# Attention block: VectorE's low half of each weight quarter taken one softmax step later

## The edit

`SPLIT_AT` maps a step to the tile and quarter that it takes. ScalarE keeps its place for the high half. VectorE looks up step t - 1 in place of step t, so that it takes the low half at the end of steps 2 to 5, 9 to 12, 17 to 20 and 25 to 28.

```diff
             for t in range(STEPS + 2):
                 if t < STEPS:
                     mask(t)
                 if 1 <= t <= STEPS:
                     normalise(t - 1)
                 if t >= 2:
                     output(t - 2)
-                if t in SPLIT_AT:
-                    split_dense_low(nc, m, dve, *SPLIT_AT[t])
+                if t - 1 in SPLIT_AT:
+                    split_dense_low(nc, m, dve, *SPLIT_AT[t - 1])
```

## The program it belongs to

```python
# q (1, 1024, 16 heads, 64), k and v (1, 1024, 2 heads, 64); chunks of 64, window of 3 chunks
logits = einsum(q, k) * 64 ** -0.5 + bias            # -inf outside the window
m = maximum(max(logits), sink)
p = exp(logits - m)
probs = p / (sum(p) + exp(sink - m))
o = einsum(probs, v)
...
proj = u @ w_in                                      # float32 weights
```

## The kernel as it stood

| | |
|---|---|
| time, median of 3 runs | 2004.98 us (2002.21 to 2007.64) |
| the profiled execution | span 2006.3 us |
| TensorE matmul busy | 1834.1 us, 91% |
| VectorE busy | 1433.6 us, 71% |
| ScalarE busy | 1071.1 us, 53% |
| TensorE busy from 150 to 170 us (steps with products) | 16.56 us of 20, granted clock 1.00 |
| TensorE busy from 230 to 250 us | 18.94 us of 20, granted clock 1.00 |
| TensorE busy from 260 to 280 us (steps without products) | 13.54 us of 20, granted clock 0.67 |

### Its profile

One profiled execution on the slowest core, in us unless ns is written; L12 is line 12 of the kernel. 1 busy time (PEld: TensorE's weight loads), 2 busy tenths in 40 slices (PEclk: granted clock), 3 DMA queues, 4 the chain that ended last, 5 costly groups with the idle time before them and its releaser, 6 DMA issues. The chain is left out here.

```text
span 2006.3 us, 35312 instructions
## 1 busy us (share of the span) xinstructions
PE 1834.1 (91%) x14136; PEld 1043.3 (52%) x14136; DVE 1433.6 (71%) x1790; ACT 1071.1 (53%) x1310; POOL 358.4 (18%) x230
## 2 busy tenths in 40 slices
PE   4988869999978999989999999579999999999965
PEld 1655554444447999974444445434444444444432
DVE  5455555777776666736575768779999988888938
ACT  3455553355343333324333411278888888888934
POOL 0000000111101112110000000014444444444400
PEclk9999979999999999999999999689999999999988
DMA  8500007573444312106132321389999999999935
GB/s 319 101 22 22 1 1 283 189 252 126 173 114 121 88 50 71 29 2 202 53 105 57 111 74 74 137 328 396 404 404 414 409 397 402 390 394 387 363 133 204
DMA packets 161716, 391.32 MB, mean 195 GB/s; under 512 B 25371, under 2 KB 102804, under 8 KB 132910
## 3 DMA queue, kind: packets, MB, share of 16 engines
q1 hardware_dynamic: 146574, 357.87, 49.4%
q0 software_dynamic: 15008, 31.56, 4.2%
HBM read 361.68 MB, written 48.68 MB: 205 GB/s over the span
## 5 line engine op out<-in xcount | busy, mean ns | idle before, releaser
L2281 PE MATMUL ps<-w_gate_up_split,gathered_t 128*128 128x512 f16 x1728 | 388.5, 382 | 8.9 <-ACT gathered_t L2355 5.1
L2447 DVE SCALAR_TENSOR_TENSOR w_gate_up_split<-w_staged,w_gate_up_split 128x2048 f16<-128x2048 f32 x144 | 328.0, 2288 | 58.3 <-ACT w_gate_up_split L2346 56.8
L2346 ACT ACTIVATE w_gate_up_split<-w_staged 128x2048 f16<-128x2048 f32 x144 | 274.6, 1908 | 48.7 <-PE ps L2281 14.5
L2281 PEld LDWEIGHTS ps<-w_gate_up_split,gathered_t 128*128 128x128 f16 x1728 | 167.8, 98 | 209.1 <-ACT gathered_t L2355 10.5
L219 PE MATMUL ps<-u_transposed,w_gates_split 128*128 128x512 f16 x1152 | 254.7, 383 | 5.8 <-PEq L144 3.0
L825 PE MATMUL ps<-u_transposed,w_dense_split 128*128 128x512 f16 x1152 | 250.5, 379 | 1.7 <-DVE w_dense_split L190 0.9
L2308 PE MATMUL ps<-w_down_split,hidden_t 128*128 128x512 f16 x864 | 195.8, 384 | 7.8 <-ACT hidden_t L2392 4.4
L219 PEld LDWEIGHTS ps<-u_transposed,w_gates_split 128*128 128x128 f16 x1152 | 113.3, 99 | 146.9 <-issue 14.8
L825 PEld LDWEIGHTS ps<-u_transposed,w_dense_split 128*128 128x128 f16 x1152 | 111.9, 98 | 142.3 <-issue 7.1
L2447 DVE SCALAR_TENSOR_TENSOR w_down_split<-w_staged,w_down_split 128x2048 f16<-128x2048 f32 x72 | 164.2, 2287 | 20.1 <-ACT w_down_split L2346 19.9
L2346 ACT ACTIVATE w_down_split<-w_staged 128x2048 f16<-128x2048 f32 x72 | 137.2, 1908 | 45.4 <-DMA w_staged<-in_w_down 23.0
(11 more groups left out here) (359 smaller groups left out, 3003.6 us busy)
## 6 DMA issues: line engine op xcount, KB each, us to landing
w_staged<-in_w_gate SPq DMA_DIRECT2D x72, 1024.0 KB, 11.8
w_staged<-in_w_up SPq DMA_DIRECT2D x72, 1024.0 KB
w_staged<-in_w_down SPq DMA_DIRECT2D x72, 1024.0 KB, 11.7
w_dense_ring<-in_w_in SPq DMA_DIRECT2D x17, 1024.0 KB, 7.6
w_ada_ring<-in_w_ada SPq DMA_DIRECT2D x8, 2048.0 KB
w_gates_ring<-in_w_in SPq DMA_DIRECT2D x24, 512.0 KB, 6.4
qkv_scratch<-delta_output POOLq DMA_DIRECT2D x20, 512.0 KB, 3.8
attention_output<-qkv_scratch SPq DMA_DIRECT2D x8, 1024.0 KB, 6.1
```

The lines of the kernel that those rows point to most:

```text
L2281: last = pe.matmul(ps[:, GU[s] + j, :], xt[:, s, xp, k, :], w16[:, j, wp, k, :], start=(k == 0 and t == 0), stop=(k == KC - 1 and t == 2))
L2346: nc.scalar.activation(split(kind, 0, int(q)), staged(m, kind, int(q)), ACT.Identity, scale=W_SCALE).then_inc(hi_ok[kind + q], 1)
L2447: nc.vector.scalar_tensor_tensor(split(kind, 1, int(q)), staged(m, kind, int(q)), W_SCALE, split(kind, 0, int(q)), ALU.mult, ALU.subtract) ...
```

## On the chip

Run time went down by 1.4%.

The kernel takes 1974.78 us with the change (median of 4 runs, 1973.80 to 1976.84) against 2003.83 us before (median of 4, 2002.21 to 2007.64): a ratio of 0.9856, 95% interval 0.9842 to 0.9870. That is 29 us less where 20 were forecast, and outside the range of 1979 to 1991.

A forecast was written before the change was run, and what follows sets the result against it. The prediction took TensorE as the longest engine in attention steps with projection products, held up by waits for the masking. Gains of 15.6 + 5, about 20 us, were to bring 2005.0 to 1985 us, range 1979 to 1991.

The forecast's parts named there:

- The twelve steps with products: Attention steps with a quarter and projection products: TensorE should run at the pace of 5.88 us, 12 steps by 1.3, 15.6 us.
- The last stretch, where steps have no products: Last four quarters, attention steps without products: 5 us in all, between 2 and 12, with low clock expected for part.
- Steps at 4.14 us leave TensorE idle a quarter of the time: Last four quarters' steps: about 3 us of TensorE work each; at the low clock an estimated 6.5 us, gain only 0.6 each.
- The upper bound for this stretch, 12 us: Last four quarters: a step took 7.16 us with a quarter, 4.14 without, so up to 3.0 each, 12 us.
- The rest of the kernel: Outside these steps nothing else moves: later weight loads are wanted several steps on, and the gain reaches the end whole.
- The rival, that VectorE's own chain is the limit: Attention steps: masking, normalisation and output copy limit; 0.69 us added 16 times, no wait won back, 2016 us; slower, chance 0.02.

## Afterwards

### Why the forecast of 20 us came out as 29

The main cause of the gain is the one that was forecast. VectorE no longer stops its own queue for a half that ScalarE makes in the same step, so the masking is in time and TensorE no longer waits for it. Before, VectorE waited 58.2 us in 16 waits for these halves and TensorE 19.0 us in 16 waits for the masking; after, both rows are gone. The larger part of what the forecast missed is TensorE's clock, as it took 5 us where its own sum at the full clock gave 12: in the last steps, which gave 14.25 of the 29.9 us gained in the stage, the waits had also brought it down to half, and without them it stayed full. The main cause was shown from the other side: with VectorE's order left alone and ScalarE's half taken one step earlier, the kernel took 1975.65 us, against 1974.78 with the change.

*The twelve steps with products, forecast 15.6 us.* Right. They fell from 6.94 and 7.42 us to 5.88, 15.7 us in all; with these twelve alone changed the kernel took 1987.71 us in place of 2002.80.

*The last stretch, where steps have no products, forecast 5 us.* Wrong in size: it gave 14.25, as the six starts of scores took 24.86 us in place of 39.11. With these four quarters alone changed the kernel took 1990.64 us. The step that failed was "Steps at 4.14 us leave TensorE idle a quarter of the time, so I expect the low clock for part of this stretch". TensorE was indeed idle three tenths of the time (busy 28.5 of the 41 us from 232 to 273), but the granted clock was 1.00 in all of it. TensorE's clock had fallen to 0.50 (1.2 GHz) right behind a stretch in which it was busy 2.57 of 5 us; after the change it was busy 3.83, 3.58 and 2.97 of 5 us in the stretches from the same step on, and kept 1.00 (2.4 GHz). The forecast took the low clock for a property of the stretch that the change would inherit, while it was a result of the waits that the change removed.

*The upper bound for this stretch, 12 us, which is four steps with a quarter by 3.0.* Too low as well. The four gave 10.2, but the bound forgot the two steps behind them, which had no wait for ScalarE's half: they took 6.73 and 5.58 us before, and 4.14 after, which is 4.0 us.

What the 14.25 us are made of was shown by filling TensorE's idle time in the kernel before with unused products, so that only the clock changed. At the full clock the six steps took 33.45 us. So the low clock was worth 39.11 - 33.45 = 5.7 us and the waits 33.45 - 24.86 = 8.6. This split is read from one profiled execution, and the kernel with these products was no faster as a whole (2005.71 us against 2002.78), for a reason that stays open; with fewer of them, 5.0 us less in the six steps came with 4.8 less in the whole kernel. The waits cost more than the 1.26 us that TensorE shows ahead of its scores: the low half delayed the masking, this the normalisation, this the turning of the probabilities, and that the next high half, a loop of 6.29 us through three engines in steps that can take 4.14.

That the clock is a cost of its own was shown from the other side, too: with a single one of these waits put back, TensorE idled 2.0 us more, and the stretch took 4.7 us more, with the steps behind the wait at 6.15 and 5.54 us. The Trainium skill describes such a clock that falls again and again where bursts of matmuls stand between waits (TensorE: Matmul & The Clock Gate, "HAM oscillation — how this bites in real kernels"), in a kernel that waits about 3 to 5 us for each transfer. The trace before agrees in that the clock fell, rose and fell again, with 0.54, 0.50, 0.84, 0.76, 0.58 and 0.50 in successive stretches of 5 us from 258 to 288 us; it differs in that no wait of TensorE there was longer than 1.3 us.

*The rest of the kernel, forecast unchanged.* Right within its spread. The next stage started 30.2 us earlier, and the medians differ by 29. The two profiled executions differ by 34.3 us, 3.0 of them in the experts' stage (692.5 us before, 689.5 after), whose length also changes between kernels that do the same there.

*The rival, that VectorE's own chain is the limit and the moved 0.69 us come on top.* It did not happen. In the last stretch VectorE is busy 29.7 of the same 41 us, at most 4.5 in a stretch of 5, and the steps of 4.14 us hold the moved 0.69.

### What to carry to other kernels

Where two engines take halves of one piece of work, put a step between them before looking for anything else: an engine that works in order and waits for a half made in the same step passes this wait on to all that stands behind it in its queue. Where a stretch shows a low granted clock, ask which waits made TensorE idle ahead of it; if the change removes them, price the stretch at the full clock as well, and count the steps behind the waits too. A test is cheap: fill the idle time with products that nobody reads, and see what the steps then take. Read the answer from the steps: here the whole kernel followed them in one such run (4.8 us for 5.0) and not in the other.

### What the runs showed of the hardware

The clock of TensorE fell without any long gap. In the kernel before no idle time of TensorE in that stretch was longer than 1.3 us, and with the low half of a single quarter left in its old place, two idle times of 1.26 us and 0.75 us were followed by a granted clock of 0.72 and 0.59 in the two stretches of 5 us from 242 to 252.

The experts' stage, with the same instructions in all kernels, took about 689.5, 692.5 or 695.7 us in the profiles, in steps of about 3 us, and no order by what was changed in the attention is to be seen: 689.5 with the change, 692.6 with the high halves taken earlier. Why is open. A difference of 3 us between two executions of this kernel is no evidence of anything in the attention stage; the starts of its stages are.
